# Order of a split weight tile's products: both high-half products first, the low-half wait behind them

## The edit

The wait for a tile is cut in two. In own tiles and forget steps, all products with the tile's high half go first (activation high, then activation low), then comes the wait for the low half, then the products with it. In the value steps the same order holds within each chunk of 128 tokens, with the wait for the low half in every chunk. The products and the splits are the same as before.

```diff
-            def wait_tile(t):
+            def wait_hi(t):
                 pe.wait_ge(w_hi_ready, t)
+
+            def wait_lo(t):
                 pe.wait_ge(w_lo_ready, t)
...
                 if half or k > 1:
-                    wait_tile(t)
+                    wait_hi(t)
...
                     nc.tensor.matmul(v_bank(c), h_hi[:, k, tok], hi[:, w], start=(k == 0), stop=False)
-                    nc.tensor.matmul(v_bank(c), h_hi[:, k, tok], lo[:, w], start=False, stop=False)
-                    return nc.tensor.matmul(v_bank(c), h_lo[:, k, tok], hi[:, w], start=False, stop=(k == KC - 1))
+                    nc.tensor.matmul(v_bank(c), h_lo[:, k, tok], hi[:, w], start=False, stop=False)
+                    if half or k > 1:
+                        wait_lo(t)
+                    return nc.tensor.matmul(v_bank(c), h_hi[:, k, tok], lo[:, w], start=False, stop=(k == KC - 1))
...
                 if k == 0:
-                    wait_tile(t)
+                    wait_hi(t)
                     wait_free(f"F{h}")
...
                 for b in range(2):
                     nc.tensor.matmul(halved(out, b), hi, halved(h_lo[:, k, :], b), start=False, stop=False)
+                if k == 0:
+                    wait_lo(t)
                 for b in range(2):
                     last = nc.tensor.matmul(halved(out, b), lo, halved(h_hi[:, k, :], b), start=False,
...
                 t = TILE[unit, s]
-                wait_tile(t)
+                wait_hi(t)
...
                     for c, w, half in mine:
-                        nc.tensor.matmul(out[:, H * half:H * half + w], a, lo[:, c:c + w], start=False, stop=False)
-                    for c, w, half in mine:
-                        last = nc.tensor.matmul(out[:, H * half:H * half + w], b, hi[:, c:c + w], start=False,
-                                                stop=(k == last_k))
+                        nc.tensor.matmul(out[:, H * half:H * half + w], b, hi[:, c:c + w], start=False, stop=False)
+                wait_lo(t)
+                for k, c, w, half in parts:
+                    last = nc.tensor.matmul(out[:, H * half:H * half + w], stationary(unit, k)[0], lo[:, c:c + w],
+                                            start=False, stop=(k == last_k))
```

## What the kernel has to compute

```python
h = rms_norm(x, norm_mix_g[l])
proj = jnp.einsum('bsd,de->bse', h, w_in[l])
u, v, q, f_logit, i_val, g_out, gate_a, gate_b = jnp.split(proj, split_pts, axis=-1)
a = gmlp_spatial_gating(jax.nn.gelu(u), jax.nn.gelu(v), ...)
y_a = jnp.einsum('bse,ed->bsd', a, w_branch_a[l])
o = hgrn2_chunkwise(q, f_logit, i_val, lb_all[l])      # then normed and gated by silu(g_out)
y_b = jnp.einsum('bse,ed->bsd', o, w_branch_b[l])
merged = jax.nn.sigmoid(gate_a) * y_a + jax.nn.sigmoid(gate_b) * y_b
x = x + jnp.einsum('bsd,de->bse', merged, w_out[l])
h = rms_norm(x, norm_ffn_g[l])
gate, up = jnp.split(jnp.einsum('bsd,df->bsf', h, w_gate_up[l]), [D_FF], axis=-1)
x = x + jnp.einsum('bsf,fd->bsd', jax.nn.silu(gate) * up, w_down[l])
return rms_norm(x, norm_final_g)
```

## Where the time went without the edit

| | before |
|---|---|
| time, median of 3 (lowest to highest) | 423.88 us (423.51 to 425.65) |
| the profiled execution: time, span of its slowest core | 423.09 us, 421.4 us |
| spans of the eight cores | 417.4 to 421.4 us |
| granted TensorE clock, by core | 0.996 to 0.997 |
| TensorE products busy | 408.0 us, 97% |
| VectorE busy | 306.5 us, 73% |
| ScalarE busy | 241.8 us, 57% |
| chain that ended last | TensorE 79%, DMA 10%, VectorE 4%, ScalarE 2% |
| bytes moved, mean rate | 88.97 MB, 211 GB/s |

### Profiler output for the unedited kernel

How to read it: one execution, slowest core, us unless ns; L and a number is a source line. 1 busy time by engine, 2 the same in 40 slices (tenths; PEclk the granted TensorE clock), 3 DMA queues, 4 the chain that set the end, 5 groups by cost and what they waited for, 6 DMA issues and landing times.

```text
span 421.4 us, 5226 instructions; the slowest of 8 cores (417.4 to 421.4 us)
## 1 busy us (share of the span) xinstructions
PE 408.0 (97%) x1962; PEld 338.9 (80%) x1962; DVE 306.5 (73%) x335; ACT 241.8 (57%) x270; POOL 8.7 (2%) x24
## 2 busy tenths in 40 slices
PE   8999999999999999998999999999999999999994
PEld 7788878888887888886888888898788788887783
DVE  2894356676869947789697445384889998888893
ACT  3981223435576726684645235445779687677762
POOL 2000002100000001000000000000000000000000
PEclk9999999999999999999999999999999999999998
DMA  7961116667667538785564164696999999999931
GB/s 200 319 234 47 51 50 151 174 185 226 184 196 221 164 100 215 236 219 179 175 224 154 62 184 139 185 297 200 344 313 295 347 341 336 307 335 333 342 133 51
DMA packets 25000, 88.97 MB, mean 211 GB/s; under 512 B 2960, under 2 KB 3088, under 8 KB 24976
## 3 DMA queue, kind: packets, MB, share of 16 engines
q1 hardware_dynamic: 23904, 85.23, 64.5%
q0 software_dynamic: 928, 3.15, 3.2%
q10 hardware_dynamic: 144, 0.26, 0.2%
HBM read 88.10 MB, written 0.53 MB: 210 GB/s over the span
## 4 chain that ended last, share of the span: by engine, by line
PE 79%; DMA 10%; DVE 4%; issue 2%; ACT 2%; SPq 0%; ACTq 0%; DVEq 0%
PE proj L1463 12%; PE proj L1465 11%; PE proj L1467 11%; PE proj L1412 5%; PE proj L1414 5%; PE proj L1416 5%; DMA raw<-w_stream 5%; DMA late_raw<-w_stream 4%; PE proj L1342 3%; PE proj L1343 3%; PE proj L1344 3%; PE ps_b L1509 3%; DMA raw<-x_t 2%; PE ps_b L1343 2%; PE ps_a L1343 2%
## 5 line engine op out<-in xcount | busy, mean ns | idle before, releaser
L531 ACT CAST w_hi<-raw 128x1024 fp32r<-128x1024 f32 x77 | 80.5, 1048 | 90.7 <-PE proj L1467 35.7
L803 DVE TENSOR_TENSOR w_lo<-raw,w_hi 128x1024 fp32r<-128x1024 f32 x77 | 93.0, 1221 | 46.5 <-ACT w_hi L531 46.3
L803 DVE TENSOR_TENSOR late_split<-late_raw,late_split 128x1024 fp32r<-128x1024 f32 x33 | 39.9, 1218 | 0.0
L531 ACT CAST late_split<-late_raw 128x1024 fp32r<-128x1024 f32 x33 | 34.4, 1052 | 6.8 <-DMA late_raw<-w_stream 6.8
L1412 PE MATMUL proj<-h_hi,w_hi 128*128 128x512 f32 x112 | 35.9, 402 | 0.0
L1414 PE MATMUL proj<-h_lo,w_hi 128*128 128x512 f32 x112 | 34.6, 390 | 0.0
L1416 PE MATMUL proj<-h_hi,w_lo 128*128 128x512 f32 x112 | 34.6, 390 | 0.0
L1463 PE MATMUL proj<-w_hi,h_hi 128*128 128x512 f32 x96 | 30.2, 395 | 1.9 <-DVE w_lo L803 1.9
L803 DVE TENSOR_TENSOR late_split<-late_raw,w_hi 128x1024 fp32r<-128x1024 f32 x22 | 26.8, 1220 | 4.4 <-ACT w_hi L531 4.3
L1465 PE MATMUL proj<-w_lo,h_hi 128*128 128x512 f32 x96 | 29.7, 390 | 0.0
L1467 PE MATMUL proj<-w_hi,h_lo 128*128 128x512 f32 x96 | 29.6, 389 | 0.0
(11 more groups left out here) (287 smaller groups left out, 814.0 us busy)
## 6 DMA issues: line engine op xcount, KB each, us to landing
raw<-w_stream SPq DMA_DIRECT2D x98, 512.0 KB, 5.0
late_raw<-w_stream SPq DMA_DIRECT2D x55, 512.0 KB, 10.5
x_apart<-x_t SPq DMA_DIRECT2D x4, 512.0 KB, 9.9
raw<-x_t SPq DMA_DIRECT2D x3, 512.0 KB, 9.7
raw<-x_t SPq DMA_DIRECT2D x2, 256.0 KB, 5.5
spatial<-w_spatial POOLq DMA_DIRECT2D x1, 512.0 KB, 6.8
hgrn_g<-rows POOLq DMA_DIRECT2D x1, 512.0 KB, 7.5
mixed<-rows POOLq DMA_DIRECT2D x1, 512.0 KB, 6.7
```

The costliest lines, as they stand in the source:

```text
L531: nc.scalar.copy(w_hi[h][:], raw[slot][:]).then_inc(w_hi_ready, 1)
L803: nc.vector.tensor_tensor(lo[:], src[:], f32(hi[:]), ALU.subtract).then_inc(w_lo_ready, 1)
```

## Measured

New time over old: 0.9963, so close to no change.

| | before | changed |
|---|---|---|
| time, median of 11 runs each, side by side | 424.75 us | 422.74 us (421.12 to 423.81) |
| ratio to before, 95% interval | 1 | 0.9963 [0.9948, 0.9978] |
| the profiled execution: time, span of its slowest core | 423.09 us, 421.4 us | 421.12 us, 419.4 us |
| spans of the eight cores | 417.4 to 421.4 us | 416.1 to 419.4 us |

The ratio leaves out disturbed runs. It is a gain of 0.37%, or 1.6 us of 424 us, with an interval of 0.9 to 2.2 us.

The account below looks back on a forecast made before the run. The prediction took the TensorE as the limit nearly everywhere, behind it the weight split and, from about 290 us, the transfers. Savings of 0.9 + 0.3 + 0.9, with a little more 2.3 us, gave 421.6 us, range 419.3 to 423.7.

Parts of the forecast that it names:

- The bound and the price: Wherever the low half comes last: the wait moves back by four products, saving at most 0.93 us; such places are few.
- 0.9 us near 197 us: Three low halves stand behind a VectorE scan at 197.8 us; 0.93 of the 1.72 us wait goes.
- 0.2 to 0.4 us near 135 us: A further 0.2 to 0.4 us goes around 135 us, kept because it lies ahead of the transfer-filled stretch.
- The extra waits: Value steps: added waits should cost nothing, since product pairs across a tile's border start 0.46 us apart, as within a tile.
- strongest way to a slower end: Value steps: 112 extra waits at 0.05 us make 5.6 us, about 429 us; slower by over 0.5% had chance 0.07.
- The transfers, as far as the time goes: Between 290 and 390 us the transfers are full and mostly take gains back; a little is kept.
- the prediction's places: Low-half waits summing to 2.4 and 1.0 us, in four pieces, among them 197.8 us, around 135 us and 394.5 us.
- the last term of the sum: At 394.5 us, behind a landing, a cast and two VectorE operations: all but about 0.1 of 1.0 us goes.
- the prediction's own sum: Whole kernel: 0.9 + 0.3 + 0.9, thus 2.1 us, and 2.3 us with a little kept from the stretch between.
- the side of 0.5% that it held the less likely: Whole kernel's time: within 0.5% of before, chance 0.43, against 0.50 for faster by over 0.5%.

## Review

### Why the prediction had the mechanism and overstated the gain

The main cause of the measured 0.37% [0.22, 0.52], 1.6 us of 424 us, is that four products with a tile's high half run while the VectorE is still making the low half, at two places ahead of the stretch that the transfers fill: near 135 us a stop of 0.38 us goes on all eight cores, and near 197 us a stop of 1.5 us or more falls to between 0.5 and 1.1 us. With the change in the steps ahead of the branch products alone (the early steps) the kernel took 422.92 us beside 423.78 us, 0.9972 [0.9956, 0.9988]; with the change in the branch products, gate, up and down alone (the later steps) 423.77 us, 1.0003 [0.9983, 1.0023].

What the prediction had right:

- The bound and the price. A wait moved back by four products of 0.23 us can save 0.93 us where the low half comes last, and the prediction counted 0.9 us near 197 us and 0.2 to 0.4 us near 135 us. On the median core these stops shrank by 0.9 and 0.38 us.
- The extra waits. The prediction's strongest way to a slower end was that the waits on the low half in the value steps cost something: there is now one in every chunk, 112 in all, where the old order had 14. They cost nothing that can be seen. The stretch from 230 to 272 us, most of it the second half of the value steps, lasts 42.19 us in every kernel, with and without them. The timeline of the changed kernel there, where the wait stands ahead of each product of line 1348:

```profile
232.64 0.39 PE L1345 MATMUL proj<-w_hi,h_lo 128*128 128x512 f32 x1
...
232.86 0.39 PE L1348 MATMUL proj<-w_lo,h_hi 128*128 128x512 f32 x1
...
233.09 0.39 PE L1344 MATMUL proj<-w_hi,h_hi 128*128 128x512 f32 x1
```

  The starts are 0.22 and 0.23 us apart, as without a wait.
- The transfers, as far as the time goes. The prediction said that gains between 290 and 390 us are mostly taken back. A stop near 330 us of 0.8 us goes on every core, and yet the time with the change in the later steps alone does not move.

That stop near 330 us is missing among the prediction's places, though all eight cores show it: the prediction went by the profile's list of waits, and that names "issue" there. In the kernel before, the low half of that tile was written until 329.84 us, and the first product came 0.09 us later:

```profile
329.93 0.70 PE L1463 MATMUL proj<-w_hi,x_hi 128*128 128x512 f32 x2 [0.64 <-issue]
```

The step that failed is the last term of the sum: 0.9 us for a stop of 1.0 us at 394.5 us, read on one core and counted as kept because behind it the TensorE runs to the end. With the change in the later steps alone, which moves the wait at that place too, the ratio was 1.0003 [0.9983, 1.0023]; 0.9 us would have been 0.9979. The traces show what the term had wrong: the stop there is not the same on each core.

- In the kernel before, one of the other seven cores has 0.42 us there and the rest 0.13 us at most. The median core takes 20.07 us from 385 to 405 us, and 20.03 with the change in the later steps alone: it had nothing to lose.
- With the change in the early steps alone, which keeps the old order at this place, six of eight cores stand still between 390 and 400 us, for 0.25 to 0.78 us, and the median core takes 20.44 us.
- In the two kernels with the new order there, one core of sixteen stands still by more than 0.15 us, for 0.42 us; it is the slowest core of the changed kernel.

So the change can earn something at this place, 0 to 0.4 us on the median core, and the 1.0 us of the sum was the longest stop that any core shows there. Without the term the prediction's own sum is 0.9 + 0.3 + 0.2 = 1.4 us, and 1.6 us was measured; that these are so near is in part luck, since the places near 197 us and at the end differ from one execution to the next. With the term the forecast was 2.3 us, 0.54%. The measured 422.74 us lies within its range, but 0.54% lies just outside the interval of the measured gain, and 0.37% on the side of 0.5% that it held the less likely, with 0.43 against 0.50.

What the prediction did not say is how a gain in the later steps is taken back. It is not that a tile's data come late: the first `down` tile's high half was there 8 us ahead of its use. ScalarE takes its work in order. A cast that waits for a landing holds the silu behind it, the silu holds the VectorE's product, and this holds the PSUM bank that the first `down` tile needs. A TensorE that comes earlier stands there longer: 0.76 to 2.22 us over the eight cores for none to 1.45 us before. With the transfers of gate, up and down cut to an eighth and the same work on ScalarE and VectorE, that stop was gone on all cores, and the changed kernel ran 419.41 us for 421.59 us of the unchanged one, 2.2 us apart (1.8 us by their ratios to the kernel before). This fits 2.1 us, the sum of the three stops near 135, 197 and 330 us.

The Trainium skill, in "PSUM — Partial Sum Buffer", section "Engine vs sequencer instructions", states that the queues of ScalarE, VectorE and GpSimd are strictly first in, first out. The trace agrees: in the changed kernel the silu starts at 380.07 us, behind a cast at 379.12 us for the fifth tile of `down`, ahead of the first one's first product at 381.68 us.

The Trainium skill, in "DMA: Bandwidth & Descriptors", section "Specifications", gives about 358 GB/s as a core's limit at the HBM. In the changed kernel the stretch from 330 to 400 us moved 328 to 331 GB/s with the transfers busy for 0.99 to 1.00 of the time, 8% under that figure.

Two things stay open. The first is why the time gains nothing from the later steps. In the traces the products of the median core end 2.2 us earlier with the change, counted from 60 us on, and 1.5 us earlier with the change in the later steps alone. Over all executions that the ratios use, the mean span of a core is 420.1 us in the kernel before, 419.6 with the change in the later steps alone, 418.9 with that in the early steps alone and 418.5 with the whole change, which ran apart from the others. So the later steps do bring the average core 0.5 us; only the slowest core, which counts, gains nothing. Two reasons are on record. With the change in the later steps alone the stop at the first `down` tile falls unevenly, about 2 us on three cores and none on one. And more cores lose clock. A mean granted clock of 0.994 or less is found on 21 of 96 cores with the change in the later steps alone and on 23 of 88 with the whole change, against 23 of 224 in the kernel before and 11 of 88 with the change in the early steps alone; such cores end 2.0 to 2.7 us behind the others of their kernel. In the traces these are the cores that ran some of their products at the lower of the clock's two levels, 1.2 GHz instead of 2.4. What share each reason has, and whether the change is why more cores lose clock, is not shown: with the change in the later steps alone the two such cores of the trace fell to the lower level in the first 19 us, where nothing was changed.

The second is why some cores get their landings later than others in an execution. It was not tried.

### What to carry to other kernels

A wait moved back by n products earns at most n products at each place where it comes last, so count the places on every core of the trace, not on the slowest alone: a stop that all cores show at the same product can be counted at its length, one that a single core shows cannot. Look also where the profile names "issue": two of the stops that mattered here stood there. Then ask of each place what comes behind it. In this kernel a gain ahead of the stretch that the transfers fill was kept (1.2 us with the change in the early steps alone). A gain inside it came back in part as a longer stop, at a place that looks unrelated, because an engine that works in order carries the wait for a landing on to work that needs no transfer.

### What the runs showed of the hardware

A long stop of the TensorE can cost more than itself. In the kernel before with the transfers of gate, up and down cut to an eighth, one core stood still near 197 us for 2.38 us. The products behind it came 0.43 us apart instead of 0.23, and the granted clock over the next four microseconds was 0.62; the ratio of the two distances is near that of the clock's two levels, 2.4 and 1.2 GHz. Two stretches of that core come first (stretch, us, busy of TensorE, its weight loads, VectorE, ScalarE, GpSimd, then granted clock, share of the transfers, GB/s), and then its timeline:

```profile
196.00:198.00 2.00, 0.53 (x3) 0.10 (x1) 1.97 (x3) 1.58 (x2) 0.00 (x0) 1.00 0.42 135
198.00:202.00 4.00, 3.24 (x10) 2.61 (x11) 2.88 (x3) 0.51 (x1) 0.00 (x0) 0.62 0.17 70
```

```profile
198.76 0.99 PE L1469 MATMUL proj<-w_hi,h_hi 128*128 128x512 f32 x2 [2.23 <-DVE w_lo L809]
199.54 1.06 PE L1471 MATMUL proj<-w_lo,h_hi 128*128 128x512 f32 x2
200.40 1.06 PE L1473 MATMUL proj<-w_hi,h_lo 128*128 128x512 f32 x2
```

By 202 us the pace was back. That core ended 2.2 us behind the next one. It does not follow every time: a stop of 2.29 us at the same place in the kernel before left the pace as it was.
